# Top-4-of-32 MoE with streamed expert weights: experts over 32 tokens in passes of 64 tokens on two column tiles instead of passes of 32 on four

## The edit

The number of tokens of an expert now chooses one of two arms of a branch on every engine. With at most 32 tokens an expert takes one pass of 32 tokens on four column tiles, as before. With more it takes passes of 64 tokens: the up product is laid on two column tiles of 64 columns, each of which takes half of w_up in two PSUM banks, and the down product on two column tiles of 64. A pass of 64 counts as two in the table, so that the numbers in it stay positions in units of 32 tokens. The gather is always for 64 tokens on two column tiles, since the next expert can be of either kind, and it moves behind the up product; the gathered tokens are turned with four transposes instead of two. The combine of an expert's last pass moves from the next expert's up phase to the end of its own. Semaphores of ring slots are now one for each of the 12 weight pieces and count in units of 32 tokens; SyncE reads the limits to wait for from the table.

```diff
--- before.py
+++ after.py
...
-ITEMS = 64
+WIDE = 64
+ITEMS = 80
...
-        xgT_flat = flat_of(bd_a[:, 0:2, :])
-        xgT = xgT_flat.rearrange("p (b j s) -> p b j s", b=2, j=4)
-        actT = flat_of(bd_a[:, 2:4, :])
-        glu = flat_of(bd_x[:, 0:2, :])
-        lin = flat_of(bd_x[:, 2:4, :])
-        sig = mod_add[:, 0, 0:256]
-        act_sb = mod_add[:, 1, 0:256]
-        rows = pT[:, :, :, :].rearrange("p a b c -> p (a b c)")[:, 0:256]
+        xgT_flat = flat_of(bd_a[:, 0:4, :])
+        xgT = xgT_flat.rearrange("p (b j s) -> p b j s", b=4, j=2)
+        actT = flat_of(bd_a[:, 4:8, :])
+        glu = flat_of(bd_x[:, 0:4, :])
+        lin = flat_of(bd_x[:, 4:8, :])
+        sig = mod_add[:, 0, :]
+        act_sb = mod_add[:, 1, :]
+        rows = pT[:, :, :, :].rearrange("p a b c -> p (a b c)")[:, 0:512]
...
-        slot_used = [sem(f"slot_used{k}") for k in range(SLOTS)]
-        up_done = sem("up_done")
-        down_done = sem("down_done")
+        slot_used = [sem(f"slot_used{j}") for j in range(PER)]
+        up_done, down_done = slot_used[KT - 1], slot_used[PER - 1]
...
+            before_this = None
             for p in range(1, E):
+                before_last = before_this
+                before_this = sp.value_load(tab[0:1, p:p + 1], min_val=1, max_val=ITEMS - 3)
                 e = sp.value_load(tab[0:1, p + T_ID:p + T_ID + 1], min_val=1, max_val=E - 1)
                 for j in range(PER):
                     k, used = slot_of(p, j)
                     if used:
-                        sp.wait_ge(slot_used[k], used)
+                        held = PER * p + j - SLOTS
+                        sp.wait_ge(slot_used[held % PER], before_this if held // PER == p - 1 else before_last)
...
-            with g.Fori(0, n_items) as i:
-                g.wait_ge(up_done, i + 1)
-                pick_bias(i + 1).then_inc(bsel_ready, 1)
+            with g.Fori(1, E) as p:
+                first = g.value_load(tab[0:1, bass.ds(p, 1)], min_val=1, max_val=ITEMS - 3)
+                g.wait_ge(up_done, first)
+                pick_bias(first).then_inc(bsel_ready, 1)
...
-            def copy_gathered(i):
-                a.wait_ge(gather_done, i + 1)
-                a.activation(xg_tok, bank[7][:, 0:256], ACT.Copy).then_inc(xg_copied, 1)
-            def sigmoid(i):
-                a.wait_ge(glu_ready, i + 1)
-                a.activation(sig, glu, ACT.Sigmoid, scale=ALPHA).then_inc(sig_ready, 1)
-            def copy_rows(i):
-                a.wait_ge(down_done, i + 1)
-                a.activation(rows, bank[6][:, 0:256], ACT.Copy).then_inc(rows_ready, 1)
+            def sigmoid(i, w):
+                a.wait_ge(glu_ready, i + w)
+                a.activation(sig[:, 0:256 * w], glu[:, 0:256 * w], ACT.Sigmoid, scale=ALPHA).then_inc(sig_ready, w)
+            def copy_next(i, w):
+                a.wait_ge(gather_done, i + w + 1)
+                a.activation(xg_tok, bank[7][:, :], ACT.Copy).then_inc(xg_copied, w)
+            def copy_rows(i, w):
+                a.wait_ge(down_done, i + w)
+                a.activation(rows[:, 0:256 * w], bank[6][:, 0:256 * w], ACT.Copy).then_inc(rows_ready, w)
+            kept = lambda i: act_kept[:, bass.ds((i >> 1) & 3, 1), :]
             a.wait_ge(tab_ready, 1)
-            copy_gathered(0)
+            a.wait_ge(gather_done, 1)
+            a.activation(xg_tok, bank[7][:, :], ACT.Copy).then_inc(xg_copied, 1)
             with a.Fori(0, E) as p:
                 first, end = items_at(a, p)
-                copy_gathered(first + 1)
-                sigmoid(first)
-                a.wait_ge(actT_done, first + 1)
-                a.activation(actT, bank[5][:, 0:256], ACT.Copy).then_inc(actT_ready, 1)
-                a.activation(c_act[:, 0:1], eps[:, 0:1], ACT.Copy).then_inc(act_stored, 1)
                 with a.If(first + 1 < end):
-                    with a.Fori(first + 1, end) as i:
-                        copy_gathered(i + 1)
-                        sigmoid(i)
-                        a.wait_ge(actT_done, i + 1)
-                        a.activation(act_kept[:, bass.ds(i & 7, 1), :],
-                                     bank[5][:, 0:256].rearrange("p (o n) -> p o n", o=1), ACT.Copy)\
-                         .then_inc(act_stored, 1)
-                copy_rows(first)
-                with a.If(first + 1 < end):
-                    with a.Fori(first + 1, end) as i:
-                        a.wait_ge(act_stored, i + 1)
-                        a.activation(actT[:, :].rearrange("p (o n) -> p o n", o=1), act_kept[:, bass.ds(i & 7, 1), :],
-                                     ACT.Copy).then_inc(actT_ready, 1)
-                        copy_rows(i)
+                    with a.Fori(first, end, 2) as i:
+                        sigmoid(i, 2)
+                        copy_next(i, 2)
+                        a.wait_ge(actT_done, i + 2)
+                        a.activation(kept(i), bank[4][:, :].rearrange("p (o n) -> p o n", o=1), ACT.Copy)\
+                         .then_inc(act_stored, 2)
+                    with a.Fori(first, end, 2) as i:
+                        a.wait_ge(act_stored, i + 2)
+                        a.activation(actT[:, :].rearrange("p (o n) -> p o n", o=1), kept(i), ACT.Copy)\
+                         .then_inc(actT_ready, 2)
+                        copy_rows(i, 2)
+                with a.Else():
+                    sigmoid(first, 1)
+                    copy_next(first, 1)
+                    a.wait_ge(actT_done, first + 1)
+                    a.activation(actT[:, 0:256], bank[4][:, 0:256], ACT.Copy).then_inc(actT_ready, 1)
+                    copy_rows(first, 1)
+                    a.activation(c_act[:, 0:1], eps[:, 0:1], ACT.Copy).then_inc(act_stored, 1)
...
-            def gather(i):
-                pe.wait_ge(oh_ready, i + 1)
+            def gather():
                 for h in range(TH):
-                    for c in range(4):
-                        ins = pe.matmul(gathered[32 * c:32 * c + 32, :], oh[:, h, :], u2[:, h, 256 * c:256 * c + 256],
-                                        start=(h == 0), stop=(h == TH - 1), tile_position=(0, 32 * c))
-                ins.then_inc(gather_done, 1)
-            def turn_gathered(i, freed=None):
-                pe.wait_ge(xg_copied, i + 1)
-                for b in range(2):
-                    ins = pe.transpose(turned[:, P * b:P * b + P], xg_tok[:, P * b:P * b + P], ident[:, :])
-                    if b == 0 and freed is not None:
-                        ins.then_inc(freed, 1)
-                ins.then_inc(xgT_done, 1)
-            def combine(i):
-                pe.wait_ge(rows_ready, i + 1)
-                pe.wait_ge(ohgT_ready, i + 1)
-                for h in range(TH):
-                    for r in range(4):
-                        part = slice(32 * r, 32 * r + 32)
-                        ins = pe.matmul(y_ps[:, r, 256 * h:256 * h + 256], ohgT[part, P * h:P * h + P], rows[part, :],
-                                        start=False, stop=False, skip_group_check=True)
+                    for j in range(2):
+                        ins = pe.matmul(bank[7][64 * j:64 * j + 64, :], oh[:, h, :], u2[:, h, 512 * j:512 * j + 512],
+                                        start=(h == 0), stop=(h == TH - 1))
+                return ins
+            def turn_gathered():
+                for b in range(4):
+                    ins = pe.transpose(bank[7][:, P * b:P * b + P], xg_tok[:, P * b:P * b + P], ident[:, :])
                 return ins
             def biases():
@@ -935,85 +927,152 @@
                         pe.matmul(y_ps[:, r, 256 * h:256 * h + 256], gateT[:, P * h:P * h + P],
                                   b_down_sb[:, 256 * r:256 * r + 256], start=(h == 0), stop=False, skip_group_check=True)
-            def up(i, p, last):
-                pe.wait_ge(bsel_ready, i + 1)
+            def bias_one():
                 for c in range(4):
-                    pe.matmul(hu[32 * c:32 * c + 32, :], bsel[:, :], b_up_parts[:, 512 * c:512 * c + 512],
+                    pe.matmul(hu[32 * c:32 * c + 32, :], bsel[:, 0:CAP], b_up_parts[:, 512 * c:512 * c + 512],
                               start=True, stop=False, skip_group_check=True, tile_position=(0, 32 * c))
-                pe.wait_ge(xg_ready, i + 1)
-                for k in range(KT):
-                    at, use = slot_of(p, k)
-                    pe.wait_ge(w_slot[at], 16 * use + 16)
-                    for c in range(4):
-                        ins = pe.matmul(hu[32 * c:32 * c + 32, :], xgT[:, k % 2, k // 2, :],
-                                        ring[:, at, 512 * c:512 * c + 512], start=False, stop=(k == KT - 1),
-                                        skip_group_check=True, tile_position=(0, 32 * c))
-                    if k == KT - 1:
-                        ins.then_inc(up_done, 1)
-                    elif last:
-                        ins.then_inc(slot_used[at], 1)
-                    if k == 3:
```

(253 more changed lines are left out.)

27 lines of the change are left out of this document (8 added, 19 removed).

## The computation

```python
logits = (t @ w_router + b_router).astype(jnp.float32)        # t (256, 1024)
top_logit, top_e = lax.top_k(logits, 4)                       # 32 experts
gate = jax.nn.softmax(top_logit, axis=-1)
...
hu = t_pad[tok] @ w_up[e] + b_up[e]                           # w_up (32, 1024, 2048)
x_glu = jnp.minimum(hu[:, 0::2], SWIGLU_LIMIT)
x_lin = jnp.clip(hu[:, 1::2], -SWIGLU_LIMIT, SWIGLU_LIMIT)
act = x_glu * jax.nn.sigmoid(SWIGLU_ALPHA * x_glu) * (x_lin + 1.0)
return act @ w_down[e] + b_down[e]                            # w_down (32, 1024, 1024)
...
y = jax.ops.segment_sum(rows * w_rows[:, None], row_token, num_segments=N + 1)[:N]
```

## The kernel as it stood

| what | value |
|---|---|
| time before, median of 3 runs | 1455.25 us (1454.85 to 1466.05) |
| profiled execution: time, span | 1453.33 us, 1451.2 us |
| granted TensorE clock, mean | 0.925 |
| PE busy | 1163.9 us, 80% of the span |
| DVE busy, ACT busy | 325.6 us, 319.5 us |
| moved by DMA | 467.58 MB, mean 322 GB/s |
| chain that ended last | PE 53%, SP's queue 21%, DMA 13%, DVE 8%, issue 4% |
| up products (L949): busy, idle before them | 452.9 us, 75.9 us, of it 73.9 us for the DMA of w_up |
| down products (L974): busy, idle before them | 209.7 us, 47.6 us, of it 27.9 us for the DMA of w_down |
| passes over all experts (count of L1321) | 53 |

### Its profile

One profiled execution on the slowest core, in us unless ns is written; L12 is line 12 of the kernel. 1 busy time (PEld: TensorE's weight loads), 2 busy tenths in 40 slices (PEclk: granted clock), 3 DMA queues, 4 the chain that ended last, 5 costly groups with the idle time before them and its releaser, 6 DMA issues.

```text
span 1451.2 us, 26669 instructions
## 1 busy us (share of the span) xinstructions
PE 1163.9 (80%) x10619; PEld 568.0 (39%) x10619; DVE 325.6 (22%) x829; ACT 319.5 (22%) x616; POOL 43.6 (3%) x114
## 2 busy tenths in 40 slices
PE   2999999995797669887788876988778876986666
PEld 1787777863243113343233421333223431331112
DVE  2044357644211011111012111121111211120012
ACT  1118873112112111111111121112111121121111
POOL 4000000030000000000000000000000000000000
PEclk9999999997799779998899997999989999997888
DMA  9744537535289999369997899958999999999991
GB/s 322 279 181 171 197 117 254 195 116 231 117 343 416 416 415 417 126 268 418 417 415 287 335 414 416 417 235 334 415 417 406 405 415 416 416 416 416 416 416 66
DMA packets 95550, 467.58 MB, mean 322 GB/s; under 512 B 8462, under 2 KB 9720, under 8 KB 59560
## 3 DMA queue, kind: packets, MB, share of 16 engines
q1 hardware_dynamic: 93040, 463.50, 79.3%
q10 hardware_dynamic: 2024, 1.72, 0.4%
q0 software_dynamic: 368, 0.57, 0.1%
HBM read 464.71 MB, written 1.05 MB: 321 GB/s over the span
## 4 chain that ended last, share of the span: by engine, by line
PE 53%; SPq 21%; DMA 13%; DVE 8%; issue 4%; ACT 1%; ACTq 0%; POOLq 0%; POOL 0%; DVEq 0%
SPq L397 21%; PE bank L949 17%; DMA ring<-in_w_up_dram 11%; PE y_ps L733 10%; PE bank L974 9%; PE y_ps L813 3%; PE bank L907 2%; PE y_ps L845 2%; PE y_ps L927 2%; DMA b_router_b<-in_b_router_dram 1%; PE bank L963 1%; DVE bd_x L1325 1%; DVE mod_add L1328 1%; DVE bd_x L1321 1%; DVE kz L1341 1%
## 5 line engine op out<-in xcount | busy, mean ns | idle before, releaser
L949 PE MATMUL bank<-ring,bd_a 128*32 128x512 f32 x3392 | 452.9, 660 | 75.9 <-DMA ring<-in_w_up_dram 73.9
L974 PE MATMUL bank<-ring,bd_a 128*32 128x256 f32 x3392 | 209.7, 393 | 47.6 <-DMA ring<-in_w_down_dram 27.9
L949 PEld LDWEIGHTS bank<-ring,bd_a 128*32 128x32 f32 x3392 | 105.1, 116 | 346.8 <-issue 169.9
L974 PEld LDWEIGHTS bank<-ring,bd_a 128*32 128x32 f32 x3392 | 111.8, 112 | 133.0 <-DMA ring<-in_w_down_dram 40.1
L733 PE MATMUL y_ps<-ring 128*128 128x256 f32 x656 | 147.7, 382 | 2.0 <-DMA ring<-in_w_in_dram 1.1
L1321 DVE TENSOR_SCALAR bd_x<-bank 128x256 f32<-128x256 f32 x53 | 22.5, 424 | 559.1 <-PE bank L949 559.1
L733 PEld LDWEIGHTS y_ps<-ring 128*128 128x128 f32 x656 | 123.0, 190 | 26.5 <-issue 9.3
L623 ACT ACTIVATE page_n<-bank 128x256 f32<-128x256 f32 x54 | 20.7, 383 | 295.6 <-PE bank L907 295.6
L1341 DVE COPY kz<-bank 128x256 f32<-128x256 f32 x53 | 22.5, 424 | 276.2 <-PE bank L986 276.2
L631 ACT ACTIVATE pT<-bank 128x256 f32<-128x256 f32 x53 | 20.3, 383 | 267.5 <-PE bank L974 267.5
L927 PE MATMUL y_ps<-pT,kz 32*128 32x256 f32 x848 | 61.3, 402 | 13.4 <-DVE kz L1341 13.4
(11 more groups left out here) (295 smaller groups left out, 896.2 us busy)
## 6 DMA issues: line engine op xcount, KB each, us to landing
ring<-in_w_up_dram SPq DMA_DIRECT2D x256, 1024.0 KB, 19.6
ring<-in_w_down_dram SPq DMA_DIRECT2D x128, 1024.0 KB, 23.1
ring<-in_w_ada_dram SPq DMA_DIRECT2D x12, 2048.0 KB, 9.6
ring<-in_w_in_dram SPq DMA_DIRECT2D x10, 2048.0 KB, 8.8
ring<-in_w_br_attn_dram SPq DMA_DIRECT2D x2, 2048.0 KB, 9.7
ring<-in_w_br_lru_dram SPq DMA_DIRECT2D x2, 2048.0 KB, 11.7
ring<-in_w_mix_out_dram SPq DMA_DIRECT2D x2, 2048.0 KB, 8.6
x_tok<-in_x_dram SPq DMA_DIRECT2D x1, 1024.0 KB, 5.4
```

Source lines behind the costliest of these rows:

```text
L949: ins = pe.matmul(hu[32 * c:32 * c + 32, :], xgT[:, k % 2, k // 2, :], ring[:, at, 512 * c:512 * c + 512], start=False, stop=(k == KT - 1) ...
L974: ins = pe.matmul(dn[32 * r:32 * r + 32, 0:256], actT[:, P * b + 32 * q:P * b + 32 * q + 32], ring[:, at, D * b + 256 * r:D * b + 256 * r ...
```

## Measured

Run time went up by 2.7%.

The changed kernel takes 1499.57 us (median of 4 runs, 1497.66 to 1503.33) against 1459.84 us before, 1.0273 times as long, 95% interval 1.0217 to 1.0329. The forecast was 1397 us, faster. It came out slower by 40 us.

The account below looks back on a forecast made before the run. The prediction took the weight stream at 416 GB/s as the bound, except around experts of three to five passes, where the ring is full. Its sum was 1455 - 44 - 14 = 1397 us, range 1374 to 1424 us.

Parts of the forecast that it names:

- slots to come free earlier: In the ring: two-pass experts read each slot once, finish up to 10 us earlier; last up pass begins after 20 us.
- Tiles of 64 columns run in pairs: In a wide pass on PE: two rounds of pairs for the same weights, up product about 14 us, down product 7.3 us.
- The rival by which the forecast named a slower result: 64-column tiles don't run in pairs: wide pass about 50 us, kernel about 1640 us; chance of slower by over 1% 0.07.
- A wide pass costs 30 us: On PE, a pass of 64 tokens takes 30 us against 32 us for two narrow ones, fixed parts shared but partly exposed.
- The gaps at the two experts of four blocks of 32 tokens close, -42 us: In the weight stream, the gaps near 780 and 950 us close, -42 us.
- Rounding 3 and 5 blocks up to 4 and 6 costs little: Experts of 3 or 5 passes lose about 10 us of PE each; first expert costs 10 us more.
- a gain of 12 us at the one of five blocks: In the weight stream, the gap near 600 us shrinks by 12 us.
- The tail gets shorter: After the last weights, the last expert as one wide pass follows the stream and ends about 14 us earlier.

## Afterwards

### Why the prediction was wrong

The prediction had the kernel bound by the weight stream, except around the big experts, where the ring of 16 slots is full and PE decides. It put a wide pass (64 tokens) at 30 us of PE against 32 us for two narrow ones (32 tokens each), expected slots to come free earlier, two gaps in the stream to close and the tail to shorten, and forecast 1397 us. Measured were 1499.6 us, against 1459.8 us before.

**The main cause is the control flow of the changed kernel: its branches and loops cost 88 us, those of the kernel before 15 us.** With the arm and the number of passes of each expert written out as straight code on PE, ScalarE and VectorE, which also saves reading them from the table, the changed kernel takes 1411.5 us, not 1499.6. The kernel before, rewritten in the same way, takes 1443.0 us, not 1457.9. The prediction's sum had no term for this at all, and that is the step that failed.

The steps between the two kernels then close. Straight code takes the kernel before from 1458 to 1443 us. Wide passes with an odd last block run narrow take it to 1386.9 us (-56 us). Rounding every big expert up to passes of 64 takes it to 1411.5 us (+25 us). Branches and loops take it to 1499.6 us (+88 us). The kernel before, run beside each of these, took 1457.4 to 1460.0 us.

Where the 88 us lie:

- *PE's branches and loops, 47 us.* With straight code on PE alone the changed kernel takes 1452.6 us. With the branches, PE stood still for up to 7.75 us ahead of an expert's first product without waiting for any engine; its waits of that kind came to 113 us, before to 28 us, and with PE's code straight to nothing. The transfers that bring instructions fell from 90 to 58 when only PE's branches and loops were taken out. What costs time are the waits at which the ring is full as well: behind the expert of three wide passes the combine ended at 681.07 us, the next product started at 688.82 us, and the weight stream ran dry from 685 us on (15 GB/s from 685 to 690 us), as its next slots were those that this expert reads. SyncE's wait for the up products of one-pass experts fell from 141 to 32 us with PE's code straight. A wait of 6.12 us at 1308.81 us, where the stream ran at its full 416 GB/s, held up no transfer; so 113 us of waits cost 47 us of time. The Trainium skill, "Runtime: NRT & Kernel Launch", section "Instruction fetch mechanics", says that instructions are fetched ahead in sequence only, and that a taken branch to a target outside the pages at hand must first fetch it by DMA; the fall in transfers and the vanished waits agree. The number of transfers alone is no measure of the cost, as the kernel before had 101 of them and only 28 us of waits. No run here separates how much of such a wait comes from weight transfers on the same DMA engines.
- *A table load in every wide pass, 28 us.* The body of the wide loop loads ScalarE's table on each pass, behind its wait for the up product. It takes 1.28 us and delays the activation by 0.6 us, and PE then stands still for 1.97 us instead of 1.35 us. A second, shorter pause follows, which is the loops' and not the load's: 0.99 us, 0.93 us with the load moved, 0.54 us with straight code on PE alone, 0.31 us with straight code on all three engines. Behind the pauses of 1.97 and 0.99 us the work began at the lower level of the granted clock (0.50, that is 1.2 GHz instead of 2.4) and the up products took 15.3 to 16.5 us instead of 13.95 us. With a sigmoid of one column ahead of the wait the load ran under the up product, and the changed kernel took 1471.6 us. The kernel before had such a load twice an expert, in its first pass only, and its sigmoid's load ahead of the wait. The Trainium skill, "ScalarE activation tables: per-element evaluation and per-set limits", section "Table sets in the compiler and the runtime", says that table loads are placed per block of code; the loop body here agrees, with one load in each of the 18 wide passes, where straight code had one in all. The loop of further passes in the kernel before called the same two functions and had no load, so whether a loop body gets one has to be read from the trace.
- *13 us* are in neither of the two runs. The four medians behind this rest have runs spread over 6 to 15 us each, so it is hardly clear of noise. It may come from the two together, from the loops' pause, or from ScalarE's and VectorE's late starts; that was not separated.

The other steps, one by one:

- *Tiles of 64 columns run in pairs.* Right. 64 up products of 64 columns take 13.95 us at full clock, 14 us were forecast. The rival by which the forecast named a slower result, that they would not run in pairs, did not happen; the result was slower for another reason.
- *A wide pass costs 30 us.* Right for the products, wrong for this code. Straight code has 18.97 us for an up pass and 10.06 us for a down pass, 29.0 us. The changed kernel has 23.1 and 10.06 us in the expert of three wide passes, 33 us, more than the 32 us of two narrow passes.
- *The gaps at the two experts of four blocks of 32 tokens close, -42 us.* They did so only in straight code, where those stretches ran at 401 and 403 GB/s. In the changed kernel the stream lost 16 and 22 us around them, against 19 and 23 us before. Such an expert kept PE for 70 to 71 us there, for 64 to 66 us before and for 59 us in straight code. SyncE's waits for slots of w_up came to 314 us in all, before to 241 us, in straight code to 157 us; those for slots of w_down to 134, 105 and 114 us. So slots of w_up did come free earlier, as forecast, but only where nothing held PE up, and slots of w_down did not.
- *Rounding 3 and 5 blocks up to 4 and 6 costs little.* The terms put it at +10 us for the first expert and left a gain of 12 us at the one of five blocks; a second expert of three blocks, late in the order, had no term. Rounding alone added 47 us to the kernel before, and 25 us to the straight code of the changed one. In the changed kernel the stream lost 22 us more than before around the first expert, 15 us more around that of five blocks, and 22 us instead of 2 us around the second of three; these hold the price of the branches too. Rounding was mis-sized, but it did not turn the sign by itself: even with it, straight code is 3% faster than the kernel before (ratio 0.9683, 0.9639 to 0.9727). No run undid it with the branches kept. If it were worth the same 47 us there, that kernel would take about 1453 us, level with the kernel before, so it is not shown either that branches without rounding would make the change slower. Of the two the branches cost more: 73 us beyond what they cost the kernel before.
- *The tail gets shorter.* Right. The loss of the stream grew by about 55 us and the span by 45 us, so about 10 us came back, of 14 forecast; PE worked for 13 us behind the last weights instead of 22 us.

The forecast of 1397 us lies between the 1386.9 and the 1411.5 us of straight code with and without rounding undone. The sizes of the work were near in the sum; what was left out was the price of choosing the work at run time.

### What to carry to other kernels

A choice at run time between two long arms has a price that busy times don't show: count the places where an engine must jump far, look there for idle time with the cause "issue", and ask whether the engine's buffers are full at that place. In a loop body with two functions on ScalarE, look where the table load lands: behind the wait it is on the path in every pass, and a tiny activation ahead of the wait takes it off. A larger pass frees the slots of a ring earlier only if nothing else delays its reads: measure how long the consumer holds an item (here 70 us with branches, 59 us without), and not only its busy time. Rounding up in the largest items falls where the ring is full; three added passes of 32 tokens cost 47 us here, nearly their whole time on PE, and 25 us as halves of wide passes.

### What the runs showed of the hardware

- PE stood still without waiting for an engine 37 times in the expert stretch, for 0.45 to 7.75 us and 113 us in all; 15 of these waits were longer than 4 us and make 87 us, 14 of them ahead of an expert's first product and one (5.44 us) in the middle of a narrow up product. In the same code with PE's branches and loops written out there were none.
- Two pauses of 1.97 and 0.99 us in a wide pass went with the lower level of the granted clock in what follows (0.50 from 605 to 609 us, 0.90 over 580 to 650 us). With pauses of 1.34 and 0.93 us it stayed up behind one pass (up products 13.93 us), and with 1.35 and 0.92 us it fell behind the next (0.50 from 615 to 617 us, up products 15.11 us); with pauses of 1.35 and 0.31 us the clock stayed at 1.00 from 580 to 660 us. Moving the table load alone raised the mean granted clock from 0.912 to 0.920 in the profiled execution (0.905 to 0.912 over all executions of the changed kernel, 0.918 to 0.930 with the load moved); straight code has 0.935.
- Straight code made ScalarE's busy time 46 us smaller (279.2 to 233.1 us), nearly the 47.5 us of the 37 of 38 table loads (1.283 us each) that went away. Of the 38, the 20 in narrow passes stood ahead of the wait for the up product; only the 18 in wide passes stood behind it.
